# Matching expert rows from row 28 on, with 24 rows that may carry a second dot

**Trace summary.** The page is one execution under the profiler, slowest core; times in us unless marked ns, Lnnn a source line. Parts: engine busy times, 40 slices in busy tenths (PEclk is TensorE's granted clock), DMA queues, the critical chain, the costliest instruction groups (busy, mean ns, idle before and its releaser), DMA issues.

```text
span 280.8 us, 3889 instructions; the slowest of 8 cores (278.0 to 280.8 us)
## 1 busy us (share of the span) xinstructions
PE 207.1 (74%) x1236; PEld 105.9 (38%) x1236; DVE 214.0 (76%) x707; ACT 82.9 (30%) x221; POOL 72.1 (26%) x82
## 2 busy tenths in 40 slices
PE   7999999999993782764365919799396694857193
PEld 3776445557863650222143402652122121212020
DVE  3556674454599999599999999998999998954461
ACT  3337335521221442139344101510101102011034
POOL 1110000000177305353002344227124422461000
PEclk9999999999999597797559996869668977795779
DMA  6999999999999999999999999999999999999940
GB/s 138 296 324 314 338 331 326 342 338 342 322 279 312 329 345 337 349 334 350 341 347 341 343 341 309 322 336 329 352 337 337 343 342 340 345 342 327 305 185 37
DMA packets 16535, 88.80 MB, mean 316 GB/s; under 512 B 2583, under 2 KB 3863, under 8 KB 7391
## 3 DMA queue, kind: packets, MB, share of 16 engines
q0 software_dynamic: 9520, 63.99, 67.4%
q1 hardware_dynamic: 6996, 24.57, 26.9%
HBM read 91.41 MB, written 0.26 MB: 326 GB/s over the span
## 4 chain that ended last, share of the span: by engine, by line
PE 38%; DMA 27%; DVE 21%; issue 7%; ACT 4%; POOL 2%; POOLq 0%; DVEq 0%; ACTq 0%
PE Q L464 36%; DMA ring<-experts,fetched 16%; DMA ring<-experts,expert 10%; DVE ring L1427 3%; DVE y_rows L1514 3%; POOL ring L1115 2%; DVE oh L1489 2%; DVE oh L1494 2%; DVE topi L1343 1%; DVE marks L1493 1%; DVE products L1433 1%; ACT L887 1%; ACT w_diag L887 1%; DVE products L1427 1%; PE Q L611 1%
## 5 line engine op out<-in xcount | busy, mean ns | idle before, releaser
L464 PE MATMUL Q<-ring,w_diag 128*64 128x512 f32 x256 | 75.5, 726 | 38.2 <-ACT w_diag L887 31.8
L1115 POOL DMA_INDIRECT ring<-experts,expert x32 | 33.8, 1056 | 110.8 <-DVE expert L1368 57.5
L464 PEld LDWEIGHTS Q<-ring,w_diag 128*64 128x64 f32 x256 | 19.2, 162 | 80.3 <-ACT w_diag L887 44.6
L1115 POOL DMA_INDIRECT ring<-experts,fetched x30 | 30.1, 1003 | 53.6 <-PE Q L464 46.5
L1427 DVE CUSTOM_DVE_ANT_0 ring<-ring,Q 128x1024 f32<-128x1024 f32 x32 | 37.3, 1215 | 2.9 <-DMA ring<-experts,expert 2.9
L1427 DVE CUSTOM_DVE_ANT_0 y_rows<-ring,Q 128x1024 f32<-128x1024 f32 x26 | 31.7, 1218 | 6.1 <-DMA ring<-experts,fetched 5.7
L887 ACT ACTIVATE acts<-dots,ss 128x4 f32<-128x4 f32 (+2 forms) x18 | 5.3, 297 | 91.2 <-DVE dots L1427 91.2
L1433 DVE CUSTOM_DVE_ANT_0 products<-ring,Q 128x1024 f32<-128x1024 f32 x20 | 24.3, 1217 | 1.2 <-PE Q L464 1.2
L887 ACT ACTIVATE w_diag<-small_t,weight 128x64 f32<-128x64 f32 x62 | 16.6, 337 | 14.4 <-DVE weight L1444 11.0
L464 PE MATMUL Q<-token_parts,mate_rows 128*128 128x512 f32 x40 | 17.3, 529 | 3.7 <-DVE mate_dots L1433 3.7
L464 PE MATMUL Q<-wq,hT 128*64 128x128 f32 x256 | 17.2, 295 | 0.0
(11 more groups left out here) (267 smaller groups left out, 309.1 us busy)
## 6 DMA issues: line engine op xcount, KB each, us to landing
wq<-w_query SPq DMA_DIRECT2D x8, 1024.0 KB, 21.5
w_conv<-w_conv SPq DMA_DIRECT2D x12, 512.0 KB, 14.9
x<-x_cols SPq DMA_DIRECT2D x8, 264.0 KB, 7.4
w_out_conv<-w_out SPq DMA_DIRECT2D x2, 1024.0 KB, 21.8
w_out_att<-w_out SPq DMA_DIRECT2D x2, 1024.0 KB, 24.1
w_first_t<-w_first SPq DMA_DIRECT2D x8, 208.0 KB, 7.7
w_uq_t<-w_uq SPq DMA_DIRECT2D x1, 768.0 KB, 11.7
ring<-experts,expert POOLq DMA_INDIRECT x32, 24.1
```

The lines of the kernel that those rows point to most:

```text
L464: return nc.tensor.matmul(out, lhsT, rhs, start=start, stop=stop)
L1115: nc.gpsimd.indirect_dma_start(ring[:, n % SLOTS, :], None, experts_d, bass.IndirectOffsetOnAxis(ap=index, axis=0), bounds_check=NK * NK - ...
```

**Timings so far.**

- time, median of 3 (lowest to highest): 282.68 us (282.32 to 283.13)
- the profiled execution: its time, span of its slowest core: 282.61 us, 280.8 us
- spans of the 8 cores: 278.0 to 280.8 us
- busy: PE, DVE, ACT, POOL: 207.1 (74%), 214.0 (76%), 82.9 (30%), 72.1 us (26%)
- DMA: 88.80 MB, mean 316 GB/s
- chain that ended last: PE 38%, DMA 27%, DVE 21%, issue 7%, ACT 4%
- issue of row 28, row 32, row 34, row 38: 157.95, 164.09, 171.66, 187.71 us
- issue of the last piece of row 63: 253.40 us

**Task.**

```python
expert = i1[flat // 16] * 128 + i2[flat % 16]       # 16 per head and token
gate = softmax(best)
ue, ve = u[expert], v[expert]
act = gelu(einsum('bthkd,btd->bthk', ue, x))
h = h + einsum('bthk,bthkd->btd', gate * act, ve)
y = rms_norm(h, final_g)
```

**Change tried.** The first matched row is 28 instead of 32, so 36 rows are matched, and 24 instead of 20 may carry a second dot. The marks come in five blocks (4, 8, 8, 8, 8 rows) instead of four of 8; the first is made before row 0 is dotted, the next two before the last choice. ScalarE scales the marks of all blocks; before, VectorE made those of the last two. Rows 16 to 19 are dotted after the match instead of before the cells. Token marks of the mates come 8 slots at a time instead of 4. TensorE runs three warm-up matmuls instead of four.

```diff
-WARM_UP = 4
+WARM_UP = 3
...
-FIRST_MATCHED = 32
+FIRST_MATCHED = 28
 MATCHED = ROWS - FIRST_MATCHED
-MAINS = 20
+MAINS = 24
...
-BLOCKS = [(0, 8), (8, 16), (16, 24), (24, 32)]
-EARLY = 2
+BLOCKS = [(0, 4), (4, 12), (12, 20), (20, 28), (28, 36)]
+EARLY = 3
...
+        sb(matching, "marks_tail", [128, 512])
...
         def block_of(g):
-            return g // 8
+            return (g + 4) // 8
...
         def mates_placed(slots):
-            return MATCHED + 1 + slots // FOUR
+            return MATCHED + 1 + slots // PART
...
             def turn_mates():
...
-                    pe.wait_ge(match_taken, mates_placed(FOUR * (i + 1)))
+                    pe.wait_ge(match_taken, mates_placed(PART * (i // 2 + 1)))
...
             read_cells(6, MATCHED // FOUR)
-            add_rows(*GROUPS[4])
-            for n in range(5, BEFORE - 2):
+            for n in range(4, BEFORE - 2):
                 add_rows(*GROUPS[n])
...
             def value_marks(blocks):
...
-                    last = act(marks[:, gs, 1, :], oh2[:, gs, :], ACT.Copy, scale=own_id[:, 0:1])
-                    if i < EARLY:
-                        for g in range(*BLOCKS[i]):
-                            last = act(marks[:, g, 0, :], oh2[:, g, :], ACT.Copy, scale=float(MARK + g))
+                    act(marks[:, gs, 1, :], oh2[:, gs, :], ACT.Copy, scale=own_id[:, 0:1])
+                    for g in range(*BLOCKS[i]):
+                        last = act(marks[:, g, 0, :], oh2[:, g, :], ACT.Copy, scale=float(MARK + g))
...
             def mark_keys(blocks):
...
-                    if i >= EARLY:
-                        for g in range(*BLOCKS[i]):
-                            V.tensor_scalar(marks[:, g, 0, :], iota_bf[:, :], key2[:, g:g + 1], float(MARK + g), ALU.is_equal, ALU.mult)
...
             def match_mates():
...
-                for a in range(0, MAINS, FOUR):
+                for a in range(0, MAINS, PART):
...
             make_numbers()
+            mark_keys(range(0, 1))
             dve.wait_ge(x2_done, 1)
             dot_rows(0)
...
-            mark_keys(range(0, EARLY))
+            mark_keys(range(1, EARLY))
             choose(3)
             mark_keys(range(EARLY, len(BLOCKS)))
             gates_of_pair(3)
             dot_rows(3)
-            dot_rows(4, 0, 1)
+            take_cells(0, 1)
             weigh(3)
-            dot_rows(4, 1)
-            take_cells(0, 1)
-            weigh(4)
             take_cells(1, MATCHED // FOUR)
             match_rows()
-            for n in range(5, BEFORE - 2):
+            for n in range(4, BEFORE - 2):
                 dot_rows(n)
                 weigh(n)
```

More of the change, by code:

```diff
@@ L397, in mates_placed @@
         def mates_placed(slots):
-            return MATCHED + 1 + slots // FOUR
+            return MATCHED + 1 + slots // PART
         def gates_taken_over(n):
-            return MATCHED + 1 + MAINS // FOUR + n
+            return MATCHED + 1 + MAINS // PART + n
         block = ctx.enter_context(nc.Block())
@@ L1544, in match_mates @@
                 chain(V.scalar_tensor_tensor(mate_token[:, :], mate_part[:, 0, :], 1.0, is_main[:, :], ALU.add, ALU.mult))
-                for a in range(0, MAINS, FOUR):
-                    shape = [128, FOUR, 2 * TOK]
-                    V.tensor_tensor(mate_at[:, a:a + FOUR].rearrange("p s a t -> p s (a t)"),
+                for a in range(0, MAINS, PART):
+                    shape = [128, PART, 2 * TOK]
+                    V.tensor_tensor(mate_at[:, a:a + PART].rearrange("p s a t -> p s (a t)"),
                                     tokens_bf[:, :, :].rearrange("p a t -> p (a t)").unsqueeze(1).broadcast_to(shape),
-                                    mate_token[:, a:a + FOUR].unsqueeze(2).broadcast_to(shape), ALU.is_equal).then_inc(match_taken, 1)
+                                    mate_token[:, a:a + PART].unsqueeze(2).broadcast_to(shape), ALU.is_equal).then_inc(match_taken, 1)
                 V.scalar_tensor_tensor(gate_kept[:, :], skip[:, :], 0.0, gate_all[:, :], ALU.is_equal, ALU.mult)
```

**Outcome.** Change in run time: +1.9%.

The change makes the kernel slower: 287.99 us (286.32 to 289.86) against 282.51 us, a ratio of 1.0191 with a 95% interval of 1.0158 to 1.0224. The profiled execution took 288.01 us and its cores spanned 277.3 to 286.2 us, where before they lay between 278.0 and 280.8 us. In some executions the cores of one die run longer at a lower granted clock; these count as slow, and kernels are compared by their other executions.

The account below looks back on a forecast made before the run. Transfers were taken to bound the kernel, with VectorE close behind. From 282.7 us, 2.8 us came off for fewer bytes, with a few tenths given back at the thin point and a few won: 280.3 us, range 278.7 to 283.0.

Parts of the forecast that it names:

- The bytes: In the DMA queue: 564 instead of 430 pairs of rows can match, so 0.95 MB less is moved.
- The term of 2.8 us: At the kernel's end: 0.95 MB less at some 340 GB/s saves an estimated 2.8 us if the full engines stay fed.
- The step that failed: Near 165 to 182 us: rows 16 to 19 are added later, yet two rows, about 6 us, remain queued at the thinnest point.
- The opposing case named in the prediction: Near 180 us: later adds of rows 16 to 23 leave the queue dry 3 to 5 us; 283.8 us; slower had 0.15.
- That VectorE would reach the first row with one dot some 5 us later: After the paired rows: VectorE reaches row 52 some 5 us later, then gains over 1 us per plain row on the DMA.
- That the indices come about 4 us earlier: Before the match: 2 x 1.30 us and four 1.2 us dots leave VectorE's chain, four 0.27 us cells return; about 4 us earlier.
- the warm-up: On TensorE: one warm-up less is worth 0 to 0.5 us.

**Why the prediction was wrong.**

The main cause is the pair of sizes: the rows are matched from row 28 instead of 32, and 24 instead of 20 of them may carry a second dot. With matching from row 32, 20 second dots and the four blocks of marks that go with them put back, and every other part of the change kept, the kernel took 1.0017 of the time before (0.9990 to 1.0044); with the change whole it took 1.0191. With only the number of second dots back at 20 it took 1.0107 (1.0041 to 1.0172), so both sizes seem to take part. The reverse, 24 second dots with matching from row 32, was not run. The traces show two ways in which the sizes cost.

First, the ring, whose 14 slots hold the fetched rows until TensorE has added them, is refilled too late. The indices of matched rows gate the fetch from row 28 instead of 32. Then TensorE has one long block for the second dots: it turns the token marks of the mates (the second tokens of the paired rows) and routes their gates. Before it does so, only rows up to 33 instead of 37 can be issued. The next refill waits until that block and the adds of rows 20 and on are through: row 34 was issued at 186.3 to 191.3 us on seven cores, where row 34 before went out at 171.0 to 176.9 us. Between 165 and 200 us the DMA engines of these cores were 72 to 90% busy instead of 99%, which is 35 us times 0.09 to 0.27, or 3 to 9.5 us of transfers; the 0.63 to 0.91 MB saved are worth 1.9 to 2.7 us at 340 GB/s. On cores 1 to 3, whose indices came latest (161.7 to 166.3 us), part of it was lost before 180 us already: on core 3 the engines were 53% busy from 165 to 170 us. The only core with row 34 out by 180.2 us kept 99% and spanned 277.3 us, below every core before.

Second, VectorE has no slack left. Its work from the first second dot to the last dot of all grew from about 68 to about 78 us: the paired stage is 24 rows of 2.6 us instead of 20, while the first second dot came no earlier (191.7 to 199.3 us on seven cores, 192.0 to 198.9 us before). Before, 3.9 to 12.5 us of waits for rows behind that dot absorbed a late core: cores that began 7 us apart ended within 3 us. After, the waits were 0 to 3.5 us and the latest core began its last dot at 277.2 us instead of 272.8 us.

How the loss divides between the two is argued and not shown. With four second dots made short, VectorE had some 3 us less work and waited 3.2 to 9.8 us for rows instead: 1.0196, so VectorE's work alone is not the limit. With rows 20 to 23 added ahead of the block the DMA engines stayed 90 to 100% busy, but VectorE waited 6.7 to 7.8 us for TensorE: 1.0282, so a fed queue alone doesn't help, though this edit also delays VectorE. With most of the gate matmuls left out, which frees TensorE for both, 1.0053.

Point by point:

- The bytes: 0.95 MB less was forecast from the count of row pairs, 0.63 to 0.91 MB was measured. The term of 2.8 us should have been 1.9 to 2.7 us.
- The step that failed: that the ring would be refilled by 182 us with two rows, about 6 us, queued at the thinnest point; no row stood behind these two rows. On seven cores it was refilled at 186 to 191 us, and on six of them the engines fell to 2 to 42% busy in a stretch of 5 us: on core 0 the engines were 61% busy from 180 to 185 us and 24% from 185 to 190 us. One size was missing from that step: routing the gates took 9.0 to 10.4 us for its 48 matmuls on the six cores whose granted clock was at 0.50 in part of it, and 5.6 us on the two at full clock, against 6.4 to 6.8 us for 40 matmuls before. And the place of the block weighs more than its length: it now stands ahead of the adds of rows 20 to 23, which release rows 34 to 37. With the sizes put back the gates took up to 8.8 us and GpSimd paused for up to 14.6 us behind row 37, at 98 to 99% busy DMA engines and 1.0017. The opposing case named in the prediction (queue dry for 3 to 5 us, 283.8 us) had this mechanism, but too small, and slower had a chance of 15%.
- That VectorE would reach the first row with one dot some 5 us later and catch up with the rows before the last one: its last second dot came 8.7 us later in the mean of the cores (253.3 against 244.5 us). On seven cores it did come to wait for rows again, for 1.7 to 3.5 us, because the rows were late too; on core 3 it never did.
- That the indices come about 4 us earlier: they did, 4.3 us in the mean of the cores (160.8 against 165.0 us). But the prediction's own terms for it, 2 x 1.30 us and four dots of 1.2 us less four cells of 0.27 us, add up to 6.3 us and not to 4; the marks that ScalarE now makes stand on the same chain. The time went again ahead of the first second dot, where VectorE waited 2.4 to 5.2 us for TensorE on six cores instead of 1.2 to 2.5 us, and where it had four more gates to take.
- The marks on ScalarE, the order of rows 16 to 19 and the warm-up: no effect that can be measured in sum (1.0017 with the sizes and their mark blocks undone). With the order alone undone the kernel stayed slow, 1.0237.

What stays open: with the gates mostly left out and the four dots short, 0.990 to 0.997 was expected and 1.0118 (1.0048 to 1.0188) measured. So relieving both did not bring back what the two accounts together promised. The saved bytes may show on one core of one execution (277.3 us); they don't in any kernel's time. The changed kernel also scatters more from execution to execution (286.3 to 289.9 us, against 282.3 to 283.1 us before, four each). That lost slack lets the slowest core through fits this; only one execution of each kernel has a trace, so it isn't shown.

The Trainium skill bears on the first mechanism in two places. The page "DMA: Bandwidth & Descriptors", section "Anatomy of one DMA — SWDGE (gpsimd) path", says that the DMA engines don't wait on semaphores: the issuing sequencer does, and the engines only work off their queues. By that, a wait of GpSimd costs transfers only once the queue is empty; the trace agrees, with a 9.84 us wait that cost nothing before (99% busy) and one of 12.03 us, with four rows fewer queued, that left the engines 24% busy. The page "TensorE: Matmul & The Clock Gate", section "What's actually happening", says that the array clock is either 1.2 or 2.4 GHz depending on how busy TensorE has lately been. The granted clock agrees on the two levels: 0.50 from 180 to 185 us on core 0 and 1.00 on core 6. Why the two cores differ is not explained by any run here.

**What to carry to other kernels.**

Where a ring feeds a saturated queue, count the rows that are issued ahead of each long block of the engine that frees slots, and price that block at the lower clock (here 9.0 to 10.4 us instead of 5.6 us): a size that moves the block four rows forward takes four rows, by estimate 12 us of transfers (4 MB at 340 GB/s), off the reserve. An engine's waits for data behind a stage are what absorbs late cores; work that uses them up moves the slowest core even where the mean looks balanced. And when two limits lie within a few microseconds, test each relief alone, and look at what else it moves: none of them winning doesn't mean that neither counts.

**What the runs showed of the hardware.**

The same block of 48 matmuls of 128x72 took 5.58 us on cores 3 and 6 and 9.02 to 10.38 us on the six others of one execution. Cores 0, 6 and 7 (9.08, 5.58 and 9.02 us) had all idled 9.44 us before the adds ahead of it, and both cores 0 and 6 were back at a granted clock of 0.98 to 1.00 from 170 to 175 us. Core 0 then fell to 0.70 and 0.50 while it was busy 4.63 and 5.00 of 5 us; what came before were short groups of matmuls with gaps of 0.56, 0.29 and 0.69 us. Core 6 had the same gaps to 0.01 us and stayed at 1.00. What makes the difference was not found.

In both kernels four cores lose time to gaps of VectorE between 84 and 99 us: 5.3 to 8.3 us on cores 4 to 7 before, 3.9 to 8.4 us on cores 0 to 3 after, and at most 0.2 us on the other four. On core 5 before, two of the gaps last 1.71 and 2.51 us and have no releaser in the core (the profile says `remote`):

```profile
92.03 0.39 DVE L1390 TENSOR_SCALAR topi_f<-topi 128x8 f32<-128x8 uint32 x1 [1.71 <-remote]
94.94 0.09 DVE L1393 MATCH_VALUE_LOAD cand<-best,cand 128x8 f32 x1 [2.51 <-remote]
```

What they are was not tested. Before, VectorE's waits for rows behind the first second dot were shorter on these cores (3.9 to 8.5 us) than on the others (10.1 to 12.5 us), so the gaps were hidden there; the changed kernel had 0 to 3.5 us of such waits left.
